# Two accumulated column blocks instead of four at the start of a hybrid decoder layer, its step chains moved, and part of the prefix issued from ScalarE's DMA queue

## The chip, the cores and the metric

One Trainium2 chip, all 8 NeuronCores in one program without communication between them. The time is that of the slowest core, in device microseconds (us). Cores 0 to 3 are one die, 4 to 7 the other.

## The reference

One layer of a hybrid decoder: RMSNorm, one input projection `w_in`, then two head groups in parallel (Mamba-2 SSD heads after a causal convolution of width 4, and sliding-window attention), a common output projection, a cross-attention to 256 memory tokens, a SwiGLU feed-forward block with 5632 hidden columns and a final RMSNorm.

```python
def mixer(h, pos, ssm0, conv0, kbuf, vbuf, lp):
    proj = h @ lp['w_in']
    z, xbc, dt_raw, q, k, v = jnp.split(proj, [s1, s2, s3, s4, s5], axis=-1)
    xbc, conv_new = causal_conv(xbc, conv0, lp['conv_w'], lp['conv_b'])
    dt = jax.nn.softplus((dt_raw + lp['dt_bias']).astype(jnp.float32))
    y, ssm_new = ssd_scan(xs, dt, a, bm, cm, ssm0)
...
def layer(x, pos, ssm0, conv0, kbuf, vbuf, mk, mv, lp):
    mix, ssm_new, conv_new, k_new, v_new = mixer(rmsnorm(x, lp['norm_mix']), ...)
    x = x + mix
    x = x + cross_attn(rmsnorm(x, lp['norm_x']), mk, mv, lp)
    x = x + ffn(rmsnorm(x, lp['norm_ffn']), lp)
```

There are 4 prompts of 2048 tokens and 128 samples of 4 tokens; D is 2048.

## The kernel before, in words

Each core has one half of a prompt (1024 own tokens) and 16 samples (64 tokens). So that no core waits for another, a core also runs the first half of its prompt, the **prefix**, through convolution and state (x, transposed, is `xpt`; its own half is `xot`). All orders are written out by hand: every engine has one list of instructions (`pe_program`, `act_program`, `dve_program`, `pool_program`, `sp_program`), and `at`/`sig` make waits and signals of named marks. A wait holds up all that stands behind it in the list of its engine.

**The start.** SP issues a small load (`nrms`) and then the 16 slices of `xpt`, k = 0 to 15, 512 KB each (L2613). ACT issues the constants (L1384 to L1388; `hvs` comes last). POOL issues the weights `wx0`, which are converted from f32 to bf16 on the way, in 5 transfers, and once DVE has cast slice 12 the blocks 4 to 9 (`wxb`, one 512 KB transfer for each; L2451). DVE casts even slices to `hTp` (L1927), ACT the odd ones (L1393); ACT squares each slice (L1396) and DVE adds the squares up in `acc_p` (L1740). TensorE (`pe_start`, L575) multiplies each slice, as it comes, with the column blocks 0, 1, 2 and half of 3: seven PSUM banks, 7 matmuls of 512 columns for each slice. Bank 7 then takes both sums of squares (L594), the second after ACT has read the first; the rest of block 3 follows. ACT makes 1/rms of them (`rstdB`, logarithm L1330, exponential L1333). ACT waits for the constants at slice 12.

**The units.** Then come 22 units of one block by 1024 tokens (32 matmuls, L561): n = 0 to 9 for the prefix and n = 10 to 21 for the own half (m = n - 10). For each unit DVE takes the two banks away and scales them (`dve_ev`, "cbuf", L1740), ACT does the fourth tap (L1281), DVE the other three (`dve_conv`, L1824), ACT the SiLU (`act_xc`, L1291), TensorE transposes (L639), ACT stores (L1300). `UB` names the bank pair of each unit; a unit waits until the pair's earlier unit is evicted. Between the units of the prefix DVE and ACT cast and square the own half (`OX`, L1851, L1307, L1311). SP issues the own slices after the last `acc_p` addition.

Between the own units stand small chains, under `if m == ...` in `pe_front`, `act_front` and `dve_front`: dt (`pe_dt`, `dve_dt_a`, `act_dt`, `dve_dt_b`), keys and values (`pe_kv`, `act_kv`, `dve_kv`, `pe_ktr`, `dve_kT`), cumulated steps (`pe_steps`, `act_steps_a`, `dve_steps_a`, `act_steps_b`, `dve_steps_b`), the sample blocks (`pe_xs`, `dve_evs`, `pe_xtrs`) and the prefix's state (`pe_prefix_state`). Tag 'p' is the prefix, 'o' the own tokens, 's' the samples. They take PSUM banks in turn from the ring 4 to 7; each bank is waited for by its earlier use. The 's' chains use the same scratch tiles as the 'o' chains (`ta`, `tb`, `tot_sb`). `dve_vl` splits the cumulated steps into three bf16 parts.

**The q stage.** `pe_qstage` computes q in 18 parts, the first in bank 0; after the second it transposes what `dve_vl` wrote (`pe_vl`, L844); from the third on it also transposes a rotated q (`pe_qtr`, L751). `act_qstage` begins with `act_qc` of part 0, after the last `act_xc`. Then come the chunks of SSD and attention, output projection, cross-attention and the feed-forward block; for all of them the start only sets when they begin.

## Time and profile before

| | us |
|---|---|
| median of 3 runs | 1839.14 (1836.31 to 1839.36) |
| the profiled execution | 1839.41 |
| span of its slowest core (core 4) | 1838.4 |
| spans of cores 0, 1, 2, 3 | 1823.5, 1830.1, 1819.6, 1828.7 |
| spans of cores 5, 6, 7 | 1830.8, 1829.2, 1822.0 |
| TensorE busy in core 4's span | 1699.3 |

About 1 us lies around the span. The rows are of core 4. Times count from the start of the span. PE is TensorE's matmuls, DVE VectorE, ACT ScalarE, POOL GpSimd, SP SyncE. PEclk is TensorE's granted clock as a share of 2.4 GHz. DMA queue q1 is SP's, q10 ACT's, q0 POOL's.

### The profile page before, as it was taken

Reading aid. Unit: us, or ns where it says so; the run is one execution under the profiler, and the core shown is the slowest. Engines: PE = TensorE matmul, PEld = TensorE weight load, DVE = VectorE, ACT = ScalarE, POOL = GpSimd, SP = SyncE. Lnnn points to the kernel's source line nnn. Section 1 sums busy time; section 2 is a strip of 40 time slices with the busy share of each in tenths; the row PEclk is TensorE's granted clock in tenths of the full one; section 3 lists DMA queues with packets and bytes.
Section 4 is the critical chain, followed back from the end, with each engine's and each line's share of the span. In section 5 each row is a group of like instructions: output and inputs, shape, how many; then the busy total and the mean of one; then the engine's idle time right before and its main releaser. Section 6 shows DMA issues by size and latency. Waiting matters only on the chain.

```text
span 1838.4 us, 32742 instructions; the slowest of 8 cores (1819.6 to 1838.4 us)
## 1 busy us (share of the span) xinstructions
PE 1699.3 (92%) x12575; PEld 972.1 (53%) x12730; DVE 718.5 (39%) x1259; ACT 514.3 (28%) x772; POOL 358.2 (19%) x479
## 2 busy tenths in 40 slices
PE   4879897989989999879999999999999999999996
PEld 1335553434434445544447844478446744774473
DVE  3895565548882224281112311133112311331137
ACT  3675544258772165261000001000000000001004
POOL 0000232058872101121011101011011201120100
PEclk8989998999988999899999999999999999999998
DMA  8950365033347988962453833447342724362445
GB/s 220 215 116 8 47 92 93 11 81 106 115 116 133 213 166 142 158 96 30 63 75 56 121 49 49 72 69 111 46 70 47 115 47 69 51 112 47 70 92 195
DMA packets 68647, 173.89 MB, mean 95 GB/s; under 512 B 8496, under 2 KB 13360, under 8 KB 66992
## 3 DMA queue, kind: packets, MB, share of 16 engines
q0 software_dynamic: 49488, 111.24, 39.4%
q1 hardware_dynamic: 18000, 60.03, 10.7%
q8 instruction: 106, 1.74, 0.4%
q10 hardware_dynamic: 1008, 0.52, 0.1%
q14 instruction: 45, 0.37, 0.1%
HBM read 263.58 MB, written 21.42 MB: 155 GB/s over the span
## 4 chain that ended last, share of the span: by engine, by line
PE 76%; DVE 9%; issue 6%; DMA 5%; ACT 3%; POOL 1%; SPq 0%; DVEq 0%; ACTq 0%; another core or an unknown queue 0%; POOLq 0%
PE ps L510 60%; PE ps L561 3%; PE ps L730 3%; PE ps L742 3%; DMA wd<-w_down 2%; DVE xr L1824 2%; DMA xr<-xpt 2%; DMA wblk<-cm 1%; DVE ymix L2091 1%; PE ps L525 1%; PE ps L808 1%; PE ps L811 1%; DVE resid L1740 1%; DVE h0f L1740 1%; DVE yA L1740 1%
## 5 line engine op out<-in xcount | busy, mean ns | idle before, releaser
L510 PE MATMUL ps<-mixT,wg 128*128 128x512 bf16 (+1 forms) x2073 | 343.6, 317 | 4.3 <-DVE mixT L1740 2.3
L510 PE MATMUL ps<-mixT,wu 128*128 128x512 bf16 (+1 forms) x2069 | 342.8, 316 | 2.3
L1707 ACT ACTIVATE sg<-ps 128x512 f32<-128x512 f32 (+1 forms) x132 | 62.4, 473 | 865.9 <-PE ps L510 862.3
L1740 DVE TENSOR_TENSOR aT<-sg,ps 128x512 bf16<-128x512 f32 (+1 forms) x132 | 70.2, 532 | 569.9 <-PE ps L510 569.4
L510 PE MATMUL ps<-wd,aT 128*128 128x256 bf16 x2432 | 271.0, 273 | 12.4 <-DMA wd<-w_down 6.1
L510 PEld LDWEIGHTS ps<-wd,aT 128*128 128x128 bf16 x2432 | 235.6, 98 | 40.8 <-issue 13.9
L510 PEld LDWEIGHTS ps<-mixT,wg 128*128 128x128 bf16 x2112 | 161.7, 98 | 169.3 <-issue 4.5
L510 PEld LDWEIGHTS ps<-mixT,wu 128*128 128x128 bf16 x2112 | 161.3, 98 | 165.9
L1740 DVE TENSOR_TENSOR resid<-resid,ps 128x256 f32<-128x256 f32 (+2 forms) x344 | 157.3, 463 | 188.8 <-PE ps L510 186.3
L510 PE MATMUL ps<-wblk,mixT 128*128 128x512 bf16 (+1 forms) x563 | 127.1, 383 | 1.3 <-issue 0.8
L2529 POOL DMA_DIRECT2D wg<-w_gate x88 | 46.9, 552 | 386.1 <-PE ps L510 372.6
L2601 POOL DMA_DIRECT2D wd<-w_down x68 | 36.3, 558 | 383.9 <-PE ps L510 381.4
L510 PEld LDWEIGHTS ps<-wblk,mixT 128*128 128x128 bf16 (+1 forms) x576 | 56.4, 100 | 67.5 <-issue 5.3
L1824 DVE SCALAR_TENSOR_TENSOR xr<-cbuf,cw,xr 128x1024 f32<-128x1024 f32 x66 | 85.2, 1292 | 4.9 <-ACT halo L1283 0.3
L730 PE MATMUL ps<-wq,hT 128*128 128x512 bf16 (+1 forms) x280 | 68.1, 396 | 0.8 <-issue 0.5
L742 PE MATMUL ps<-wz,hT 128*128 128x512 bf16 (+1 forms) x277 | 66.1, 383 | 2.2 <-ACT zs L1456 1.6
L1740 DVE TENSOR_TENSOR resid<-ps,xin 128x512 f32<-128x512 f32 (+1 forms) x36 | 24.4, 688 | 88.9 <-DMA xin<-xo 59.1
L561 PE MATMUL ps<-hTp,wx 128*128 128x512 bf16 x126 | 36.4, 455 | 24.5 <-DMA wx<-w_x 13.0
L561 PE MATMUL ps<-hT,wxb 128*128 128x512 bf16 x249 | 55.2, 379 | 0.4
L561 PE MATMUL ps<-hTp,wxb 128*128 128x512 bf16 x187 | 46.7, 411 | 3.9 <-DVE cbuf L1740 3.7
L2529 POOL DMA_DIRECT2D wu<-w_up x88 | 47.3, 575 | 2.8 <-issue 2.7
L730 PEld LDWEIGHTS ps<-wq,hT 128*128 128x128 bf16 (+1 forms) x288 | 28.5, 103 | 34.3 <-issue 6.8
(381 smaller groups left out, 1928.9 us busy)
## 6 DMA issues: line engine op xcount, KB each, us to landing
wg<-w_gate POOLq DMA_DIRECT2D x88, 256.0 KB, 8.7
wu<-w_up POOLq DMA_DIRECT2D x88, 256.0 KB, 11.9
wd<-w_down POOLq DMA_DIRECT2D x50, 320.0 KB, 7.5
h0f<-sssm SPq DMA_DIRECT2D x16, 512.0 KB, 4.7
s_ssm<-h0f SPq DMA_DIRECT2D x16, 512.0 KB, 2.9
wblk<-w_out POOLq DMA_DIRECT2D x16, 512.0 KB, 14.1
xin<-xo SPq DMA_DIRECT2D x32, 256.0 KB, 10.0
wblk<-cm POOLq DMA_DIRECT2D x16, 512.0 KB, 16.6
```

The source lines that it names most:

```text
L510: i = pe.matmul(out, lhsT=lhs[k], rhs=rhs[k], start=(k == 0), stop=(k == n - 1))
L525: i = pe.transpose(pt[:, k, 0:rows], src[0:rows, kk * 128:(kk + 1) * 128], identb[0:rows, 0:rows])
L561: return pe.matmul(bank(UB[n] + half), lhsT=wcol(cc, k), rhs=src, start=(k == 0), stop=(k == NK - 1))
L730: m = pe.matmul(o, lhsT=own(i)[:, k], rhs=wq[h][:, k], start=(k == 0), stop=(k == NK - 1))
L742: m = pe.matmul(o, lhsT=own(i)[:, k], rhs=wz[h][:, k], start=(k == 0), stop=(k == NK - 1))
L808: pe.matmul(bank(b).rearrange("p (a t) -> p a t", a=4), lhsT=kT[g * 64:(g + 1) * 64, k0 * 128:(k0 + 1) * 128], rhs=rhs, start=True, stop=F ...
L811: pe.matmul(bank(B.of[(nm, j, u)]).rearrange("p (a t) -> p a t", a=4), lhsT=identb, rhs=bc(mb.unsqueeze(1), [128, 4, 128]), start=False, s ...
L1707: act.activation(out=sg[k % 2][:, 0:gsz], in_=bank(B.of[('fg', n, c2, gi)])[:, 0:gsz], func=AF.Silu).then_inc(*sig('act.sg', n, c2, gi))
L1740: dve.tensor_tensor(out=out, in0=in0, in1=in1, op=op).then_inc(*sig(*(mark or ('dve.step',))))
L1824: dve.scalar_tensor_tensor(out=acc, in0=cb[:, k:k + HALF], scalar=cw[:, cc, k:k + 1], in1=acc, op0=ALU.mult, op1=ALU.add).then_inc(*sig(*( ...
L2529: pool.dma_start(out=dst[n % 2][:, k0:k0 + 4], in_=src[n, :, k0:k0 + 4]).then_inc(*sig('%s%d' % (nm, n % 2), n, by=16))
L2601: pool.dma_start(out=wd[m % 2][:, fq:fe, :], in_=w_down[:, d0 + fq * 256:d0 + fe * 256].rearrange("p (f n) -> p f n", n=256)).then_inc(*si ...
```

## The change

- `pe_start` multiplies with the blocks 0 and 1 only: four banks, 4 matmuls a slice. The two sums of squares go to banks 6 and 7, without a wait between them. Blocks 2 and 3 become ordinary units behind them.
- `wx0` has 256 columns in place of 512 and comes in 4 transfers; the blocks 2 to 11 have a tile and a transfer each. POOL issues blocks 2 and 3 when DVE has cast slice 10, and 4 to 9 after slice 12.
- Prefix units rotate over three bank pairs, `(0, 2, 6)`. `UB` of the own units becomes `(2, 0)`; the last unit's pair is banks 0 and 1.
- The sample chains get scratch tiles of their own (`tas`, `tbs`, `tot8`) and move ahead: `dve_dt_a('s')` from m = 6 to 5, right behind `dve_dt_a('o')`; `pe_steps` 'o' and 's' from m = 9 and 10 to 7; ACT's and DVE's steps to m = 7 to 9; `ktr('B')` from m = 8 to 9.
- `dve_vl` moves from behind the last convolution to m = 10 and 11; `dtm` and `dve_xw(8)` from the front of the q stage to its ninth part.
- Slices 1, 3, 5 and 7 of `xpt` are issued by ACT, ahead of the constants, and no more by SP.
- Some marks share a semaphore (`act.ecs`, `pe.dt`, `pe.xtr`).

```diff
+    wx0 = A.put("wx0", [128, NK, 256], BF16)
+    wxb = [None, None] + A.ring("wxb", 10, [128, NK, 128], BF16)
...
-    UB = [0, 2, 4, 6] + [(0, 2)[i % 2] for i in range(18)]
+    UB = [(0, 2, 6)[i % 3] for i in range(10)] + [(2, 0)[i % 2] for i in range(12)]
...
-            for n in range(4):
-                for half in range(1 if n == 3 else 2):
+            for n in range(2):
+                for half in range(2):
                     i = pe_unit_k(n, half, k)
...
         for half in range(2):
-            if half == 1:
-                pe.wait_ge(*at('act.rs', 'ln', 'p', 0))
-            pe.matmul(bank(7), lhsT=onesf, rhs=acc_p[:, half * 512:(half + 1) * 512], start=True, stop=True).then_inc(*sig('pe.ss', 'p', half))
-        pe.wait_ge(*at('act.rs', 'ln', 'p', 1))
-        pe_unit_bank(3, 1)
-        for k in range(NK):
-            i = pe_unit_k(3, 1, k)
-        i.then_inc(*sig('pe.xb', 3))
+            b = pe_bank((6 + half,), ('ss', 'p', half), ('act.rs', 'ln', 'p', half))
+            pe.matmul(bank(b), lhsT=onesf, rhs=acc_p[:, half * 512:(half + 1) * 512], start=True, stop=True).then_inc(*sig('pe.ss', 'p', half))
...
     def act_front():
+        for k in (1, 3, 5, 7):
+            act.dma_start(out=xslot_p[k], in_=xpt[:, k, :]).then_inc(*sig(XSEM[k], 'xp', k, by=16))
...
             if m == 5:
                 dve_dt_a('o', 128, 8)
+                dve_dt_a('s', TS, 1)
...
             if m == 6:
                 dve_dt_b('o', 128, 8, dt_o[:, 0:8, :], dtA_o[:, 0:8, :])
-                dve_dt_a('s', TS, 1)
+                dve_dt_b('s', TS, 1, dt_o[0:TS, 8:9, :], dtA_o[0:TS, 8:9, :])
...
             if m == 10:
                 dve_kv('S')
-                dve_steps_b('o', 8, 128, 0, dt_o[:, 0:8, :])
+                dve_vl(0)
             if m == 11:
-                dve_steps_a('s', 1, TS, 8)
+                dve_vl(1)
                 dve_xss(1)
                 dve_evs(2)
                 dve_kT('S')
...
         dve_conv(NX - 1)
-        dve_steps_b('s', 1, TS, 8, dt_o[0:TS, 8:9, :])
-        dve_vl(0)
-        dve_vl(1)
...
-        pool.wait_ge(*at('dve.acc', 'cv', 12))
-        for cc in range(4, 10):
-            pool.dma_start(out=wxb[cc // 4][:, cc % 4], in_=w_xbc[cc // 4 - 1, :, cc % 4]).then_inc(*sig(XW[cc], 'xw', cc, by=16))
+        for cc in range(2, 10):
+            if cc in (2, 4):
+                pool.wait_ge(*at('dve.acc', 'cv', 8 + cc))
+            pool.dma_start(out=wxb[cc], in_=w_xbc[cc - 2]).then_inc(*sig(XW[cc], 'xw', cc, by=16))
...
-        for k in range(NK):
+        for k in [k for k in range(NK) if k not in (1, 3, 5, 7)]:
             sp.dma_start(out=xslot_p[k], in_=xpt[:, k, :]).then_inc(*sig(XSEM[k], 'xp', k, by=16))
```

## Rows read from the trace of the kernel before

**Rows 1.** The page: busy time and share of the span, by engine

```profile
PE 1699.3 (92%) x12575; PEld 972.1 (53%) x12730; DVE 718.5 (39%) x1259; ACT 514.3 (28%) x772; POOL 358.2 (19%) x479
```

**Rows 2.** Waits, 60 to 400 us: who waited for whom: total, times, longest

```profile
PE ps L844 <- DVE ltok L1903: 9.4, 1, 9.4
...
PE ps L510 <- DVE ta L1740: 6.4, 1, 6.4
```

**Rows 3.** Timeline of DVE, casts of slices 6 and 10: start, duration, [idle before]

```profile
36.84 0.75 DVE L1927 TENSOR_SCALAR hTp<-xph,nrms 128x1024 bf16<-128x1024 f32 x1 [3.73 <-DMA xph<-xpt]
...
44.03 0.75 DVE L1927 TENSOR_SCALAR hTp<-xr,nrms 128x1024 bf16<-128x1024 f32 x1 [0.33 <-DMA xr<-xpt]
```

**Rows 4.** DMA queues, 5 to 15 us: packets, MB, share of 16 engines' time

```profile
q0 software_dynamic: 300, 0.60, 40.7%
```

**Rows 5.** DMA queues, 15 to 25 us

```profile
q0 software_dynamic: 232, 0.86, 53.6%
q1 hardware_dynamic: 234, 0.86, 28.4%
q10 hardware_dynamic: 231, 0.01, 1.6%
```

**Rows 6.** DMA queues, 35 to 48 us

```profile
q1 hardware_dynamic: 1182, 4.30, 97.6%
```

**Rows 7.** DMA queues, 56 to 80 us

```profile
q0 software_dynamic: 638, 2.29, 60.1%
q1 hardware_dynamic: 783, 2.88, 39.1%
```

**Rows 8.** Tile xpx (slices 13 to 15): issue duration ns, first and last start; landing

```profile
L2614 SPq DMA_DIRECT2D xpx<-xpt x3: 1453/4083/4841, 21.7 to 30.7; - x3
...
DMA to landing us min/median/max: 20.3/23.9/26.7
```

**Rows 9.** Windows, 25 to 30 us: PE, PEld, DVE, ACT, POOL, PEclk, DMA, GB/s

```profile
25.00:30.00 5.00, 2.70 (x7) 0.71 (x7) 0.30 (x1) 0.78 (x1) 0.00 (x0) 0.55 0.93 197
```

**Rows 10.** Timeline of PE: start, duration, operation, count, [idle before]

```profile
56.50 1.10 PE L594 MATMUL ps<-xpx,cst 128*128 128x512 f32 x2
...
187.32 3.66 PE L510 MATMUL ps<-wdk,hT 128*128 128x256 bf16 x32
...
219.71 5.45 PE L510 MATMUL ps<-wdk,hT 128*128 128x256 bf16 x32 [6.39 <-DVE ta L1740]
...
264.93 7.08 PE L561 MATMUL ps<-hT,wxb 128*128 128x512 bf16 x31
...
304.89 0.27 PE L751 MATMUL ps<-identb,qbf 64*128 64x64 bf16 x4
```

**Rows 11.** Timeline of DVE: start, duration, operation, count, [idle before]

```profile
61.73 2.36 DVE L1740 TENSOR_TENSOR cbuf<-ps,rstdB 128x1024 f32<-128x1024 f32 x2 [5.24 <-ACT rstdB L1333]
...
136.11 1.92 DVE L1953 TENSOR_REDUCE acc_s<-xr 128x64 f32<-128x1024 f32 x1
...
144.06 1.23 DVE L1740 TENSOR_TENSOR cbuf<-ps,rstdB 128x1024 f32<-128x1024 f32 x1 [5.04 <-ACT rstdB_s L1325]
...
280.79 4.24 DVE L1824 SCALAR_TENSOR_TENSOR xr<-cbuf,cw,xr 128x1024 f32<-128x1024 f32 x3
...
285.77 1.02 DVE L1888 MEMSET vtok<- 128x1152 bf16 x1 [0.19 <-issue]
...
292.34 0.26 DVE L1903 TENSOR_SCALAR ltok<-vtok 128x384 bf16<-128x384 bf16 x1 [0.46 <-DVE vtok L1897]
```

**Rows 12.** Timeline of ACT: start, duration, operation, count, [idle before]

```profile
52.88 1.13 ACT L1393 ACTIVATE hTp<-xpx,nrms 128x1024 bf16<-128x1024 f32 x1
...
137.30 0.16 ACT L1341 ACTIVATE rcol<-ps 128x8 f32<-128x8 f32 x1
140.04 1.28 ACT L1330 ACT_TABLE_LOAD   x1 [2.58 <-PE ps L605]
...
287.37 1.24 ACT L1466 ACTIVATE qbf<-ps,rcol 64x512 bf16<-64x512 f32 x2
```

More of the change, by code:

```diff
@@ L575, in pe_start @@
     def pe_start():
-        for n in range(3):
+        for n in range(2):
             pe_unit_bank(n, 0)
             pe_unit_bank(n, 1)
-        pe_unit_bank(3, 0)
         for k in range(NK):
@@ L583, in pe_start @@
                 pe.wait_ge(*at(XGSEM[XG.index(k)], 'x0', k))
-            for n in range(4):
-                for half in range(1 if n == 3 else 2):
+            for n in range(2):
+                for half in range(2):
                     i = pe_unit_k(n, half, k)
-                if k == NK - 1 and n < 3:
+                if k == NK - 1:
                     i.then_inc(*sig('pe.xb', n))
@@ L669, in pe_front @@
         pe_start()
-        for n in range(4, NX):
+        for n in range(2, NX):
             m = n - NP
@@ L1259, in act_dt @@
     def act_dt(tag, rows, n):
-        t1, t2 = ta[0:rows, 0:n * 16], tb[0:rows, 0:n * 16]
+        t1, t2 = (tas, tbs) if tag == 's' else (ta, tb)
         act.wait_ge(*at('dve.dt', 'dta', tag))
@@ L1265, in act_dt @@
         act.wait_ge(*last('act'))
-        act.activation(out=t2, in_=t2, func=AF.Ln, bias=one_col[0:rows]).then_inc(*sig('act.dtl', tag))
+        act.activation(out=t2, in_=t2, func=AF.Ln, bias=one_col[0:rows]).then_inc(*sig('act.ecs', 'dtl', tag))
     def act_tap(n):
@@ L1328, in act_rstd @@
                 act.wait_ge(*at('pe.ss', tag, half))
-                b = 7 if tag == 'p' else B.of[('ss', tag, half)]
+                b = B.of[('ss', tag, half)]
                 act.activation(out=r[:, half * 512:(half + 1) * 512], in_=bank(b), func=AF.Ln, scale=1.0 / D,
@@ L1367, in act_steps_b @@
         we = wend[0:rows, t0:t0 + n].rearrange("p a b -> p (a b)")
-        act.activation(out=we, in_=we, func=AF.Exp).then_inc(*sig('act.wexp', tag))
+        act.activation(out=we, in_=we, func=AF.Exp).then_inc(*sig('act.ecs', 'wexp', tag))
     def act_kv(tiles):
@@ L1434, in act_front @@
                 act_kv((6, 7))
-                act_dt('s', TS, 1)
                 act_sxc(0)
+            if m == 7:
+                act_steps_a('o', 8, 128, 0)
+                act_steps_a('s', 1, TS, 8)
+            if m == 8:
+                act_steps_b('o', 8, 128, 0)
+                act_steps_b('s', 1, TS, 8)
             if m == 9:
@@ L1757, in dve_dt_a @@
         b = bank(B.of[('dt', tag)])[0:rows, 0:n * 16].rearrange("p (a h) -> p a h", a=n)
-        t1 = ta[0:rows, 0:n * 16].rearrange("p (a h) -> p a h", a=n)
+        t1 = (tas if tag == 's' else ta).rearrange("p (a h) -> p a h", a=n)
         c0 = {'p': 9, 'o': 0, 's': 8}[tag]
@@ L1767, in dve_dt_b @@
     def dve_dt_b(tag, rows, n, dt, dtA):
-        t1 = ta[0:rows, 0:n * 16].rearrange("p (a h) -> p a h", a=n)
-        t2 = tb[0:rows, 0:n * 16].rearrange("p (a h) -> p a h", a=n)
-        dve.wait_ge(*at('act.dtl', tag))
+        t1, t2 = [t.rearrange("p (a h) -> p a h", a=n) for t in ((tas, tbs) if tag == 's' else (ta, tb))]
+        dve.wait_ge(*at('act.ecs', 'dtl', tag))
         dve.tensor_scalar(out=t1, in0=t1, scalar1=0.0, scalar2=None, op0=ALU.max).then_inc(*sig('dve.step'))
@@ L2121, in dve_qstage @@
                 dve.tensor_copy(out=vs_al, in_=v_tok[0:TS, 8, :, 0:64]).then_inc(*sig('dve.sw', 'vsal'))
+            if u == 8:
+                tt(dtm, bc(dtA_o[0:TS, 8, :].unsqueeze(1), [TS, 16, 16]), bc(onehot.unsqueeze(2), [TS, 16, 16]), ALU.mult, 'dve.sm', 'dtm')
+                dve_xw(8)
             if u == 6:
@@ L2459, in pool_front @@
         for cc in (10, 11):
-            pool.dma_start(out=wxb[2][:, cc % 4], in_=w_xbc[1, :, cc % 4]).then_inc(*sig(XW[cc], 'xw', cc, by=16))
+            pool.dma_start(out=wxb[cc], in_=w_xbc[cc - 2]).then_inc(*sig(XW[cc], 'xw', cc, by=16))
         pool_halo(0)
```

72 lines of the change are left out of this document (33 added, 39 removed).

## The prediction

> **What bounds the kernel now.** TensorE is busy for 92% of the span [rows 1]; the change touches only the first 400 us, so I read the waits of that stretch first, then the timelines. Whatever TensorE gains before the q stage, the rest should keep: chunks, projections and feed-forward start their transfers from TensorE's own progress. Three kinds of limit follow each other.
>
> First, to 62 us, the prefix's slices. DVE waited for slices 6 and 10 [rows 3]. The last three are issued from 21.7 to 30.7 and land after 20.3 to 26.7 us, the last therefore at 30.7 + 20.3 = 51.0 [rows 8]. Second, from the first eviction at 61.7 to the reduction of the samples' squares at 136.1 + 1.9 = 138.0 DVE works nearly without a gap [rows 11]; of this stretch only the start can move. Third, from 144 us TensorE leads, and two of its waits stand out: 6.4 us for a small DVE operation on `ta` and 9.4 us for DVE's `ltok` [rows 2].
>
> How the queues share the 16 DMA engines decides the first stretch. From 15 to 25 us the three queues moved 232, 234 and 231 packets [rows 5]: one each in turn, whatever its size. The Trainium skill ("DMA: Bandwidth & Descriptors", Queues, rings and completion order) says the same of a DMA engine, a round robin by packets over the queues that have work; by that rule the trace agrees. A slice is 144 packets (512 KB by 4.30 MB / 1182 [rows 6]), 9 for each engine. A converted weight packet costs 10 us x 16 x 0.536 / 232 = 0.37 us, one of SP's 0.194 us, one of ACT's small constants 0.01 us [rows 5]. Alone a slice takes 13 x 144 / 1182 = 1.6 us [rows 6]; beside weights 24 x 144 / 783 = 4.4 us by packets [rows 7], and by the sum of the two prices 9 x 0.56 = 5.0 us. I take 5.0.
>
> **Part A, the start.** Removed ahead of the slices: half of `wx0`; its packets halve too, to the price of 10 x 16 x 0.407 / 300 = 0.22 us [rows 4]. Added: a second queue with slices. A round is now 0.22 + 0.19 + 0.19 = 0.60 us at full use, 0.70 at the 84% that rows 5 add up to. `wx0`, slices 0 2 4 6 and slices 1 3 5 7 are 36 rounds each, so all eight slices land 22 to 25 us after about 3 us: at 27, where before slice 6 had landed at 36.8 [rows 3]. Slices 8 to 10 then have only constants beside them (1.9 us each): slice 10 at 32.7, before 44.0 [rows 3].
>
> But now the change gives much of this back. POOL issues blocks 2 and 3 at that very cast, and 4 to 9 two slices later. From about 35 us the weights' queue is never empty; slice 12 and the three behind it are 3.4 slices at 5.0 us, so slice 15 lands at 52, before 51.0. ACT, which was late with its cast then (52.9 [rows 12]), is not late now: 52 + 1.1 cast [rows 12] + 1.1 square + 1.2 addition (the `cbuf` operation of the same shape [rows 11]) = 55.5, where the sums of squares began at 56.5 [rows 10]: 0.9 gained. The constants are behind four slices on ACT's queue: seven transfers of 9 packets an engine, 63, which pass turn by turn with SP's last 72; the last one lands 9 rounds ahead of slice 15, at 47. ACT waits there at slice 12 and has the 5 us to catch up: 0, and some 2 us if slice 15 comes early.
>
> The sums of squares: 56.5 to the eviction at 61.7 was 5.2 us [rows 10, 11], with two products of 1.1 us at the full clock. With its bank of its own the second no longer waits for ACT; at the full clock that gives 0.9. But TensorE will have 4 matmuls every 5 us; from 25 to 30 us, with 7 in 5 us, its clock stood at 0.55 [rows 9], at the lower level of 1.2 GHz almost throughout. I take the low clock: both products double, + 2.2, - 0.9: 1.3 lost. Blocks 2 and 3 are moved behind the sums, 2 x 7.1 us [rows 10]; DVE needs block 2 only after two evictions and a convolution, 2.4 + 4.1 us, and so on: hidden with 1 to 2 us to spare; without that cover each us late is a us lost. **A: + 0.9 - 1.3 = - 0.4 gained**, bounds - 6 (slice 15 at 57) and + 9 (weights flow too late to matter, slices at 1.9 us).
>
> A page speaks against the queue part: the Trainium skill ("DMA: Bandwidth & Descriptors", Issuing engines are not separate DMA queues) says that queues share the same engines and interleave. By that sentence the second queue is worth nothing of itself; by the rows' turns it gives the slices 2 of 3 turns. At slice 15 both come out nearly the same, since the early gain is limited by what follows.
>
> **Part B, the own half's 1/rms.** TensorE no longer queues the own sums behind a late unit: with a third bank pair it runs ahead and waits for the 138.0 reduction instead. Then ACT is last: free at 137.3 + 0.2, table load 1.3 at once rather than at 140.04 [rows 12]. That is 2.6 us earlier; TensorE's next unit gains 2.4. **B: 2.4.**
>
> **Part C, own units and q stage.** The 6.4 us wait: a key/value product takes the bank of the samples' dt, released a whole unit later. Released at m = 5, the wait goes, and the product runs in 3.66 instead of 5.45 us [rows 10]: 8.2. What is late next is nothing: DVE's evictions there had waited for TensorE, not the reverse. The moved step matrices cost 1.1 us there and give it back later; the shared semaphores and sample tiles add no instruction, and save two table loads beside other work. So the last unit starts 8.5 ahead: 264.9 [rows 10] becomes 256.4 (on the old clock, without A and B), ends at 263.3.
>
> The 9.4 us wait: `dve_vl` took from 285.8 to 292.6 [rows 11]. Moved, it stands between DVE and the last unit: that unit's eviction comes at 269.5 instead of 263.4. The q stage's first bank is that unit's, so TensorE stands from 267.0 to 270.7. Behind the eviction: convolution 20 (to 274.7), `vl` of the samples 1.6, small copies 0.9, convolution 21 to 281.4, where it ended at 285.0 [rows 11]. So only 3.6 us are gained there, but nothing stands behind it: SiLU 1.1 us, the two q copies 1.2 [rows 12], rotations 2, and TensorE goes on. POOL's sample convolution starts 3.4 us earlier too and ends near 286.6; ACT's SiLU of it 0.6, two copies of `vl` 2.0 and a q copy 0.7, DVE's rotation 1.0, two small copies 0.7 and a transposition 0.3 follow (estimates by operations of the same shapes). The second q transposition, 304.9 before [rows 10], so comes at 291.9. **C: 13.0**, bounds 8.5 (all of the `ltok` wait is replaced) and 17.8 (8.4 and the whole 9.4). `dtm` and `xw8`, 1.6 us, go beside q products in which DVE idles for more than 2 us each: 0, at worst 1.6.
>
> **Sum**: - 0.4 + 2.4 + 13.0 = 15.0. The profiled execution took 1839.4, median 1839.1: 1824.4, and 1824.1 by the median; I say 1824.
>
> **The rivals.**
> 1. *The start gains in full.* If the weights' first packets come late, or take fewer turns, the last slices land at 1.9 us each: slice 15 at 42, `acc_p`, held by ACT's wait for the constants, at 48: A = + 8. 1839 - 8 - 15.4 = 1816. For it: before, weights were issued when slices were nearly done, so no row shows how fast they begin to take turns from a busy SP queue. Against: both were busy in rows 7.
> 2. *The start loses.* Rounds of 0.70 us and a last slice at 57: A = - 6, 1830.
> 3. *The q stage gains little*, because DVE with `vl` inside becomes the bound and TensorE waits twice in place of once: C = 8.5, 1828.
> 4. *Slower than before.* One mechanism: the weights' queue takes more than its turn. Eight transfers of 72 packets an engine x 0.37 = 27 us; if the last four slices wait for all of it, slice 15 lands at 35 + 27 + 7 = 69 and A = - 17: 1841. It decides once slice 15 lands after about 67, and measurably after 71. Against it: the equal turns [rows 5].
> 5. *The change does not remove the waits*, since another old use of the same banks holds them: then 1837. I followed each bank's turn; the released uses are all older.
>
> **How the numbers follow.** Forecast 0.55 (1819 to 1829), rival 1 0.15, rivals 2 and 3 0.2, rival 4 0.05, rival 5 0.05. Range 1813 to 1831, which leaves out rivals 4 and 5 and a start that gains over 10 us. A measurement of this kernel tells 0.2%, 3.7 us, from no change. Faster 0.90, same 0.07 (rival 5 and the near half of rival 4), slower 0.03.
>
> **What would show it.** Right: slice 6 cast near 27, slice 15 near 52, sums of squares near 55.5 with a clock of 0.5; own eviction 10 at 141 plus A; no wait on `ta`, none on `ltok`; a new TensorE wait of about 4 us on `cbuf` before the first q product; chunk stage 15 us earlier. Wrong: slice 15 well before 45 or after 60, evictions 2 and 3 waiting for TensorE, own slices late for DVE, or gains lost again behind the q stage.

## The result and the profile after

The changed kernel takes 1831.2 us (median; 1838.7 for the kernel before on the same chip). Its time is 0.9963 of that before, 95% interval 0.9949 to 0.9978: **faster by 6.8 us, where 15 were forecast**, and just outside the range. Executions in which one half of the chip ran at a visibly lower clock are left out of every ratio here.

The spans of the cores differ by more than the effect, so I read the steps from the start times of a few instructions, as the mean over the eight cores of one profiled execution of each kernel (us):

| mean of eight cores | before | after |
|---|---|---|
| cast of slice 6 / 10 / 12 | 35.2 / 42.0 / 45.3 | 26.7 / 33.6 / 40.1 |
| cast of slice 14 / 15 | 48.9 / 50.8 | 48.8 / 53.8 |
| first sums of squares | 54.4 | 57.4 |
| from the copy of the last 1/rms columns to eviction 10 | 12.4 | 15.2 |
| eviction 10 to the second q transposition | 161.1 | 146.7 |
| second q transposition | 302.4 | 294.1 |
| span | 1827.8 | 1819.2 |

"The copy of the last 1/rms columns" is a small VectorE operation (`nst`) right behind eviction 9. Differences are taken between rounded means and are good to 0.1 us.

Against the prediction's steps: the start (A) lost 3.0 us instead of 0.4; the own half's 1/rms (B) lost 2.8 instead of gaining 2.4; own units and q stage (C) gained 14.4, forecast 13.0. Their sum, 8.6, less 0.3 in the stretches between, is the 8.3 at the second q transposition; the mean span is 8.6 shorter, so what is gained there is kept, as predicted.

The prediction's own rows are of core 4, and that core would have flattered it: in the changed kernel core 4 started its sums at 51.4 us, 4.8 ahead of the next earliest, so there the second q transposition came some 17 us earlier. No step of the forecast knows of such a spread between cores, and with the mean of the eight it drops out in part.

The DMA queues of the slowest core (1) of the changed kernel from 35 to 40 us; columns are packets, MB and the share of the 16 engines' time that the packets took:

```profile
DMA packets 414, 0.79 MB, mean 157 GB/s; under 512 B 225, under 2 KB 225, under 8 KB 414
...
q1 hardware_dynamic: 208, 0.77, 58.1%
q10 hardware_dynamic: 206, 0.01, 2.2%
```

ScalarE's queue (q10) moves hardly a byte, takes every other turn, and both together keep the engines busy for only 60% of the time. Compare the queue of the slices in [rows 6].

VectorE in the same core, start and duration, and in brackets how long it stood idle before and what ended that:

```profile
26.50 0.75 DVE L1922 TENSOR_SCALAR hTp<-xph,nrms 128x1024 bf16<-128x1024 f32 x1 [1.53 <-DMA xph<-xpt]
...
33.16 0.75 DVE L1922 TENSOR_SCALAR hTp<-xr,nrms 128x1024 bf16<-128x1024 f32 x1
...
40.11 0.75 DVE L1922 TENSOR_SCALAR hTp<-xr,nrms 128x1024 bf16<-128x1024 f32 x1 [3.55 <-DMA xr<-xpt]
...
49.87 0.75 DVE L1922 TENSOR_SCALAR hTp<-xpx,nrms 128x1024 bf16<-128x1024 f32 x1 [6.03 <-DMA xpx<-xpt]
...
58.07 1.23 DVE L1736 TENSOR_TENSOR xpx<-xpx,xpx 128x1024 f32<-128x1024 f32 x1 [4.79 <-ACT xpx L1392]
```

These are the casts of slices 6, 10, 12 and 14 and the last addition. Slice 6 comes 10 us earlier than in [rows 3], which are of core 4 (8.5 us in the mean of the cores); slice 12 and all behind it are waited for.

TensorE around the own sums, same core (the answer to [rows 10]):

```profile
124.21 1.01 PE L634 MATMUL ps<-identb,xcb 128*128 128x128 bf16 x8 [3.83 <-ACT xcb L1285]
130.93 3.54 PE L612 MATMUL ps<-cst,rstdB 128*128 128x1 f32 x16 [5.70 <-ACT xs_p L1294]
134.33 9.65 PE L563 MATMUL ps<-hT,wx 128*128 128x512 bf16 x32
143.82 0.61 PE L634 MATMUL ps<-identb,xcb 128*128 128x128 bf16 x8
144.27 1.94 PE L600 MATMUL ps<-acc_a,cst 128*128 128x512 f32 x4
```

and ScalarE, VectorE behind it (the answers to [rows 11, 12]):

```profile
145.43 1.28 ACT L1324 ACT_TABLE_LOAD   x1 [5.11 <-PE ps L600]
```

```profile
138.97 1.91 DVE L1948 TENSOR_REDUCE acc_s<-xr 128x64 f32<-128x1024 f32 x1
...
149.44 1.23 DVE L1736 TENSOR_TENSOR cbuf<-ps,rstdB 128x1024 f32<-128x1024 f32 x1 [7.57 <-ACT rstdB_s L1319]
```

VectorE's reduction ends at 140.9, but the own sums only start at 144.3: TensorE stood for the bank of the prefix's 1/rms products (5.70), and the unit behind that wait took 9.65 us where the others take 7.07. The window of 133 to 144 us shows the clock (the third value from the end: PEclk 0.70, between the levels of 1.2 and 2.4 GHz; the mean of a stretch in which TensorE first stood and then ran the slow unit; at the full level again from 144 us):

```profile
133.00:144.00 11.00, 11.00 (x43) 5.29 (x44) 8.55 (x13) 4.31 (x6) 0.01 (x1) 0.70 0.79 124
144.00:151.00 7.00, 7.00 (x37) 3.45 (x35) 1.56 (x2) 4.34 (x8) 0.68 (x2) 1.00 0.00 0
```

It is not VectorE that comes last, as I had it, but TensorE.

TensorE's waits from 60 to 305 us, the answer to [rows 2]: us in total, times, longest.

```profile
PE ps L612 <- ACT xs_p L1294: 5.7, 1, 5.7
PE ps L724 <- DVE cbuf L1736: 3.9, 1, 3.9
PE ps L634 <- ACT xcb L1285: 3.8, 1, 3.8
PE ps L838 <- DVE Bt L1841: 2.0, 1, 2.0
PE ps L745 <- DVE qbf L1736: 1.0, 1, 1.0
```

The waits on `ta` and `ltok` are gone; in front of the first q product stands the one on `cbuf` that was forecast at 4 us.

### The profile page after: what moved, and what is told of

Same layout as the page of the kernel before. It is cut to its first block, busy times and chain, and to the rows that moved or that the text cites. A ratio compares the mean times of both kernels' runs of the same rounds, so it can differ in the third digit from the quotient of the medians.

```text
span 1826.6 us, 32895 instructions; the slowest of 8 cores (1808.6 to 1826.6 us)
## 1 busy us (share of the span) xinstructions
PE 1709.2 (94%) x12730; PEld 971.5 (53%) x12730; DVE 718.1 (39%) x1259; ACT 507.8 (28%) x768; POOL 358.2 (20%) x480
## 4 chain that ended last, share of the span: by engine, by line
PE 80%; DVE 7%; DMA 5%; issue 4%; ACT 2%; SPq 1%; POOL 1%; DVEq 0%; ACTq 0%; POOLq 0%
PE ps L512 62%; PE ps L563 5%; PE ps L736 3%; PE ps L724 2%; DMA xpx<-xpt 2%; DMA wblk<-cm 1%; DVE xr L1819 1%; DMA wd<-w_down 1%; DVE ymix L2086 1%; PE ps L527 1%; SPq L2611 1%; PE ps L802 1%; PE ps L805 1%; DVE acc_a L1736 1%; DVE h0f L1736 1%
## 5 line engine op out<-in xcount | busy, mean ns | idle before, releaser
L512 PE MATMUL ps<-mixT,wg 128*128 128x512 bf16 (+1 forms) x2112 | 347.7, 318 | 2.1 <-DVE mixT L1736 2.1
L563 PE MATMUL ps<-hT,wxb 128*128 128x512 bf16 x320 | 72.5, 386 | 0.0
L563 PE MATMUL ps<-hTp,wx 128*128 128x512 bf16 x64 | 24.2, 541 | 34.7 <-DMA wx<-w_x 14.9
L563 PE MATMUL ps<-hTp,wxb 128*128 128x512 bf16 x256 | 56.4, 379 | 0.1
L563 PEld LDWEIGHTS ps<-hT,wxb 128*128 128x128 bf16 x320 | 31.5, 99 | 37.1 <-issue 2.4
```

Of the source, the lines that this page charges most:

```text
L512: i = pe.matmul(out, lhsT=lhs[k], rhs=rhs[k], start=(k == 0), stop=(k == n - 1))
L563: return pe.matmul(bank(UB[n] + half), lhsT=wcol(cc, k), rhs=src, start=(k == 0), stop=(k == NK - 1))
```

## The experiments

Each ratio is to the kernel before, timed beside it. Ratios have intervals of 0.13 to 0.35% to either side, so the small ones are told apart by the start times rather than by time. Means over the eight cores of each profiled execution, us:

| kernel | slice 6 | slice 15 | sums | last columns to eviction 10 | sums to prefix state | sums to second q transp. | mean span | ratio |
|---|---|---|---|---|---|---|---|---|
| before | 35.2 | 50.8 | 54.4 | 12.4 | 187.2 | 248.0 | 1827.8 | 1 |
| changed | 26.7 | 53.8 | 57.4 | 15.2 | 181.1 | 236.7 | 1819.2 | 0.9963 |
| e1_one_queue | 30.6 | 47.7 | 51.4 | 14.9 | 182.0 | 237.6 | 1814.8 | 0.9930 |
| e2_hold | 26.9 | 47.0 | 50.6 | 15.2 | 185.5 | 241.1 | 1817.2 | 0.9926 |
| e3_queue_only | 28.2 | 53.2 | 57.4 | 12.0 | 187.0 | 247.6 | 1831.0 | 0.9992 |
| e4_rc | 26.9 | 52.7 | 56.3 | 10.5 | 179.3 | 234.9 | 1819.1 | 0.9918 |
| e5_const_late | 26.7 | 55.7 | 59.4 | 15.1 | 180.1 | 235.8 | 1821.6 | 0.9969 |
| e6_vl_back | 27.0 | 54.8 | 58.4 | 15.2 | 181.0 | 237.5 | 1820.8 | 0.9957 |
| e7_dt_late | 26.9 | 53.6 | 57.2 | 15.0 | 189.6 | 245.9 | 1829.3 | 1.0015 |
| e8_order | 32.5 | 51.7 | 55.3 | 10.5 | 178.8 | 234.4 | 1817.0 | 0.9930 |
| e9_merge | 26.2 | 48.4 | 52.0 | 15.1 | 180.9 | 236.6 | 1815.5 | 0.9930 |
| e10_best | 29.4 | 45.6 | 49.3 | 10.5 | 180.4 | 236.1 | 1812.6 | 0.9913 |
| e12_both_back | 26.1 | 54.1 | 57.8 | 15.0 | 189.3 | 246.9 | 1827.2 | 1.0001 |

How far such means can be trusted, kernels with the same code in a stretch show. The changed kernel, e4, e6, e7 and e12 start alike: slice 6 at 26.1 to 27.0, slice 15 at 52.7 to 54.8, the sums at 56.3 to 58.4. e1 and e8 start alike too, and differ by 4 us, with slice 15 at 47.7 and 51.7: in e1 three cores cast it at 42.1 to 42.8 and five at 49.9 to 51.7, in e8 all eight at 50.8 to 52.6. Why the cores fall into two groups is not known. So a difference at the start counts from about 2 us, and against a kernel with one queue from about 4. Behind the start the means lie closer: with the same code there (changed, e1, e2, e5, e9) eviction 10 to the second q transposition took 146.6 to 147.0 us, and the sums to the second q transposition (without e2) 235.8 to 237.6.

### The start: which part slows the last slices

**The queue part undone** (e1_one_queue), on the changed kernel:

```
-        for k in (1, 3, 5, 7):
-            act.dma_start(out=xslot_p[k], in_=xpt[:, k, :])...
...
-        for k in [k for k in range(NK) if k not in (1, 3, 5, 7)]:
+        for k in range(NK):
             sp.dma_start(out=xslot_p[k], in_=xpt[:, k, :])...
```

> The changed kernel with all sixteen slices of the prefix on SyncE's queue again. Theory 1 (what slows the last slices is the weights' queue beside them, and the second queue is worth nothing of itself, since the bytes ahead of each slice are the same): mean over the cores of the cast of slice 6 26 to 28 us (26.7 changed), of slice 15 53 to 54.5 (53.8), sums of squares 56.5 to 58 (57.4), and the time within 0.2% of the changed kernel's. Rival (the second queue holds something back: the constants behind its four slices, or its slices against SyncE's): slice 15 and the sums come 2 us or more earlier and the time falls by 2 us or more. Rival of the other sign (the second queue carries the start): slice 6 past 31, sums past 60, time up by 3 us.

Measured: slice 6 at 30.6, slice 15 at 47.7, sums at 51.4. Theory 1 falls: with the second queue slice 6 is 3.9 us earlier, and slice 15 6.1 us later (by the start of e8, which is the same code, 5.8 earlier and 2.1 later). For the last slices the rival holds in its sign; its size is 2 to 6 us. The ratio (0.9897 to 0.9964) overlaps that of the changed kernel, so the times alone don't separate the two; the mean span is 4.4 us less.

**The queue part alone** (e3_queue_only), the same two edits the other way on the kernel before:

```
+        for k in (1, 3, 5, 7):
+            act.dma_start(out=xslot_p[k], in_=xpt[:, k, :])...
...
-        for k in range(NK):
+        for k in [k for k in range(NK) if k not in (1, 3, 5, 7)]:
             sp.dma_start(out=xslot_p[k], in_=xpt[:, k, :])...
```

> The kernel before with only the queue part: slices 1, 3, 5 and 7 of the prefix on ScalarE's queue. Theory 1 (bytes ahead decide, not turns): slice 6 cast at 33 to 36 (35.2 before), slice 15 at 50 to 52 (50.8), sums of squares within 1 us of 54.4, time within 0.2% of before. Rival (turns decide: two of three turns for slices instead of one of two): slice 6 at 29 to 31, sums 2 to 4 us earlier, time 2 to 4 us less.

Slice 6 comes at 28.2 (7 us earlier), slice 15 at 53.2 and the sums at 57.4, 3.0 us later than before. Neither expectation had this: slice 6 gains more than either said, and something takes back more than that by slice 15. The time is the same within its interval (0.9992, 0.9962 to 1.0021).

**Weights held back** (e2_hold), on the changed kernel:

```
-            if cc in (2, 4):
-                pool.wait_ge(*at('dve.acc', 'cv', 8 + cc))
+            if cc == 2:
+                pool.wait_ge(*at('dve.acc', 'cv', 14))
+            if cc == 4:
+                pool.wait_ge(*at('dve.acc', 'p', NK - 1))
```

> The changed kernel with the weights of blocks 2 and 3 issued at the cast of slice 14 instead of 10, and those of blocks 4 to 9 at the last addition of the prefix instead of the cast of slice 12. Theory 1 (the last four slices cost 5 us each because weight packets take every other turn): from slice 10 (mean 33.6) on they land at about 1.9 us each, slice 15 cast at 43 to 46 instead of 53.8, sums of squares at 47 to 49 instead of 57.4, and the first eviction near 53, unless the constants hold ScalarE at slice 12. Time 7 to 10 us less than the changed kernel if units 2 and 3 find their weights, which are then due at about 53. Rival (the pace of the last slices has another cause, such as SyncE's issues or buffers that come free late): slice 15 stays past 50 and the time within 2 us. Second rival (the gain is taken by weights that now come late): sums at 48 but evictions 2 and 3 wait for TensorE, and the time falls by less than 4 us.

Slice 15 came at 47.0 and the sums at 50.6, so weights do slow the last slices (by 6.8 us at least, since none of these casts of slice 15 waited for its slice: each followed ScalarE's work on slices 12 to 14, which on six cores had waited 0.9 to 2.8 us for the constants). But slices 10 to 12 still took 6.1 us for two, with no weights issued yet: theory 1 explains only a part. Little of it reaches the end: 2.4 us at the second q transposition (291.7 against 294.1), 2.0 in the mean span, and the interval of the ratio (0.9894 to 0.9959) overlaps that of the changed kernel. From eviction 0 to the copy behind eviction 9 the stretch grew from 69.4 to 74.5 us. Not TensorE but VectorE waited there, for the own half's slices, which now share the engines with weights issued later (core 5, VectorE's waits from 50 to 135 us):

```profile
DVE hT L1846 <- DMA xdk<-xot: 7.0, 1, 7.0
```

**The small packets.** What is left is ScalarE's queue. Its seven transfers of constants are 1008 packets, 63 for each engine; the last four, `hvs`, are 576 of them, of 64 bytes each. In the kernel with one queue they go first, beside slices and weights; core 1 from 10 to 15 us:

```profile
q1 hardware_dynamic: 182, 0.66, 49.3%
q0 software_dynamic: 183, 0.33, 47.7%
q10 hardware_dynamic: 182, 0.02, 3.3%
```

and from 30 to 35 us the slices are alone:

```profile
q1 hardware_dynamic: 479, 1.75, 102.3%
q10 hardware_dynamic: 3, 0.00, 0.0%
```

Three queues: a round is 5 x 16 / 182 = 0.44 us, which the packets of slice (0.22) and weights (0.21) fill; a small packet is free. Alone: 80 / 479 = 0.17 us for a slice packet. But with the small ones only beside the slices, in the changed kernel from 35 to 40 us above, 80 / 206 = 0.39 us for a round: a turn of a packet that is busy for 0.01 us costs 0.22. I had priced it at 0.01.

That is one core and one stretch, and the price is not fixed. With both queues full and in strict turns, the slices' queue moved 231 to 358 packets in the eight cores of the changed kernel from 30 to 35 us (0.35 to 0.22 us a round), and 449 in core 0 of e2_hold (0.18, so 0.01 for the turn, as I had it). What makes the turn dear in one place and not in another the traces do not show.

**The constants late, with one queue** (e5_const_late) was to test this without a second queue for slices:

```
-        for k in (1, 3, 5, 7):
-            act.dma_start(out=xslot_p[k], ...)
-        act.dma_start(out=cst, in_=consts)...
...
             act.activation(out=xslot_p[k], in_=xslot_p[k], func=AF.Square)...
+            if k == 5:
+                act.dma_start(out=cst, in_=consts)...
...
-        for k in [k for k in range(NK) if k not in (1, 3, 5, 7)]:
+        for k in range(NK):
```

> The kernel with one queue (all sixteen slices on SyncE's queue), but with ScalarE's seven small transfers of constants issued behind its square of slice 5 and not at its very start. Theory (the constants' 1008 small packets take turns against slice packets, and each costs an engine some 0.16 to 0.2 us where only one other queue is busy, but almost nothing where two others fill the gap): slice 6 comes as early or earlier than with the constants in front (30.6 mean there), and slices 10 to 15 take 3 to 3.5 us each beside the small packets, slice 15 at 52 to 56 instead of 47.7, as in the changed kernel (53.8), time 3 to 7 us above the kernel with one queue. Rival (what slows the last slices in the changed kernel is the sharing of the slices between two queues, not the constants): slice 15 within 1.5 us of 47.7, or earlier.

Slice 6 at 26.7, slice 15 at 55.7, sums at 59.4: both numbers are near those of the second queue, but only the first for the same reason. Slice 6 comes as early with no second queue, so its gain is the absence of the constants in front, not the slices' second turn. The late number is forecast and yet no proof of the theory. The slices did not slow down: slice 10 to 12 took 1.8 us each, where 3 to 3.5 were expected, and at 40 us core 1 had 78 slice packets to go, where the changed kernel had 333. What came late were the constants themselves, for which ScalarE waits at slice 12, ahead of its casts of 13 and 15; core 1:

```profile
53.10 0.21 ACT L1394 ACTIVATE a_neg<-hvs 128x16 f32<-128x16 f32 x1 [12.66 <-DMA hvs<-hv]
```

On the eight cores this wait took 7.5 to 14.1 us, and the cast of slice 15 followed 3.4 us behind it without a wait for the slice. In the changed kernel the same cast waits for the slice, on all cores; core 1:

```profile
55.81 1.15 ACT L1389 ACTIVATE hTp<-xpx,nrms 128x1024 bf16<-128x1024 f32 x1 [4.04 <-DMA xpx<-xpt]
```

So late constants cost in two ways: by their turns beside the slices, and by ScalarE's wait for them. The second sets the cast of slice 15 here, on seven of eight cores of e3_queue_only, and in part in e2_hold; the first has to be shown by the next kernel, in which, as in the changed one, every last cast waits for its slice.

**Fewer small packets** (e9_merge), on the changed kernel, is the dose:

```
-        for i in range(4):
-            act.dma_start(out=hvs[:, i, :], in_=hv[i].partition_broadcast(128))...
+        act.dma_start(out=hvs.rearrange("p a b -> p (a b)"),
+                      in_=hv.rearrange("a b -> (a b)").partition_broadcast(128))...
```

> The changed kernel with the four transfers of hvs (128 packets of 64 bytes each) made into one (128 packets of 256 bytes): the same bytes in 432 fewer small packets, 27 fewer turns at each engine. Theory (it is the number of small packets beside the last slices that costs, about 0.2 us for each turn where only the slices' queue is busy): slice 15 cast 3 to 5.5 us earlier, at 48 to 51 instead of 53.8, sums of squares at 52 to 54.5, time 2 to 5 us less than the changed kernel. Rival (bytes, or the sharing of the slices between two queues): slice 15 within 1 us of 53.8.

The same bytes in 27 fewer turns at each engine: slice 15 at 48.4, 5.4 us earlier; the sums at 52.0, 5.4 earlier; 27 x 0.22 = 5.9 by the dear rows, less by the cheaper ones. All eight cores cast slice 15 between 46.2 and 50.8, and the five kernels that start like the changed one have means of 52.7 to 54.8, so this is clear of their spread. Nothing behind the sums moved (236.6 us to the second q transposition, 236.7 in the changed kernel), and the gain is in the time (0.9930, 0.9915 to 0.9945; mean span 3.7 us less). With the bytes equal, the number of small packets is the cause (or that of the transfers, which fell with it from four to one).

### The own half's 1/rms

**The transposition earlier** (e4_rc), on the changed kernel:

```
-            if n == 9:
+            if n == 5:
                 pe_rc('p')
...
-            if n == 9:
+            if n == 5:
                 act_rc('p')
```

> The changed kernel with the prefix's 1/rms transposition taken behind block 5 instead of block 9. Theory B (between units 9 and 10 TensorE waits for the bank of this product, which ScalarE frees late, so that unit 10 starts late and at the lower clock and the own sums behind it come after the reduction of the samples' squares): the wait of 5.7 us on the copy to xs_p goes from in front of unit 10, the gap from the copy of the last 1/rms columns to eviction 10 falls from 15.2 us (mean of the cores) to 9.5 to 12, time 3 to 5 us less than the changed kernel. Rival (another wait of the same length takes its place, such as the own slices' casts for unit 10, or the reduction stays last and nothing changes): gap 13.5 us or more, time within 2 us.

The gap fell from 15.2 to 10.5 us, on every core, as theory B had it. But only 1.8 us of the 4.7 were left at the prefix state (kernels of the same code lie between 180.1 and 182.0 there), and the mean span is that of the changed kernel (1819.1, 1819.2), so the ratio (0.9887 to 0.9949) is not to be read as more. TensorE, core 1:

```profile
126.18 7.07 PE L563 MATMUL ps<-hT,wx 128*128 128x512 bf16 x32
133.09 0.61 PE L634 MATMUL ps<-identb,xcb 128*128 128x128 bf16 x8
133.53 1.94 PE L600 MATMUL ps<-acc_a,cst 128*128 128x512 f32 x4
140.42 0.66 PE L604 MATMUL ps<-acc_s,cst 128*128 128x64 f32 x2 [4.95 <-DVE acc_s L1948]
140.87 9.67 PE L563 MATMUL ps<-hT,wx 128*128 128x512 bf16 x32
```

This is what the prediction had drawn for the changed kernel: unit 10 at full speed, then a wait for the reduction. The idle stretch is now in front of unit 11, which pays for it with 9.67 instead of 7.07 us, at a granted clock of 0.72 from 141 to 150 us:

```profile
141.00:150.00 9.00, 9.00 (x32) 3.54 (x31) 5.14 (x5) 6.08 (x10) 0.68 (x2) 0.72 0.12 35
```

**The samples' sum behind unit 11** (e8_order), with one queue and the earlier transposition as well:

```
     def pe_ss_own():
...
+    def pe_ss_samples():
         pe.wait_ge(*at('dve.acc', 's'))
...
             if m == 1:
+                pe_ss_samples()
                 rsel['r'] = (4, 5, 6, 7)
```

> Three edits on the changed kernel: one queue for the slices, the prefix's 1/rms transposition behind block 5, and the sum of the samples' squares (for which TensorE waited 5.0 us with the transposition moved, and ran unit 11 at the lower clock in 9.7 instead of 7.1 us) behind unit 11 instead of ahead of it. Theory B (TensorE leads from here on, so that every us it saves at the own sums comes through to the q stage): no wait over 1 us at the samples' sum, unit 11 in 7.1 us; prefix state 173 to 176 us behind the first sums (179.3 with the transposition moved alone, 181.1 in the changed kernel); first sums at 51.4; time 8 to 13 us under the changed kernel, about 1818. Rival (VectorE is the bound of the own units once TensorE is 5 us further ahead, so that banks come free late): prefix state at 178 or more behind the sums, time 1820 to 1825.

The wait went, and another came: 178.8 us from the sums to the prefix state, against 179.3. The rival holds. (The time says little here: in this run slice 6 came at 31.8 to 33.3 us on all cores, 1.9 later than in e1_one_queue in the mean, before any of the edits but the queue's could act.) TensorE's waits, core 1:

```profile
PE ps L636 <- ACT xs_p L1297: 7.7, 2, 4.8
```

Banks that ScalarE frees with its copies to `xs_p` are last now. TensorE does not lead this stretch as freely as I had written; it is 5 us from the next bound.

### Own units and q stage

**`vtok` and `ltok` last again** (e6_vl_back):

```
-                dve_vl(0)
...
-                dve_vl(1)
...
         dve_conv(NX - 1)
+        dve_vl(0)
+        dve_vl(1)
```

> The changed kernel with the operations on vtok and ltok back at the end of VectorE's front, behind the last convolution. By the prediction's step C: TensorE's wait on ltok comes back with some 9 us and the one on cbuf ahead of the first q product (3.9) goes, so that the second q transposition comes 4 to 6 us later against the first sums of squares (236.7 us behind them in the changed kernel, mean of the cores, 248.0 before); time 4 to 6 us above the changed kernel. Rival (the moved operations only shift VectorE's own end, and the wait on ltok would be short once the sample chain is early): 1 us or less.

0.8 us at the second q transposition (237.5 against 236.7; 0.6 counted from eviction 10), the rival's side, and hardly more than kernels of the same code differ by. The wait on `ltok` does return, and as much goes; core 1:

```profile
PE ps L838 <- DVE ltok L1898: 7.9, 1, 7.9
...
PE ps L838 <- DVE Bt L1841: 0.4, 1, 0.4
```

7.9 + 0.4 us here against 3.9 + 2.0 + 1.0 on `cbuf`, `Bt` and `qbf`, and 0.5 on `csL`, 7.4 in all, in the changed kernel. Moving `vl` traded one wait for four.

**The samples' step-size chain a unit later** (e7_dt_late): `act_dt('s')`, `dve_dt_a('s')`, `dve_dt_b('s')` one own unit later, `pe_steps('s')` and what hangs on it at m = 10, 11 and behind the last convolution:

```
             if m == 5:
                 act_dt('o', 128, 8)
-                act_dt('s', TS, 1)
...
             if m == 6:
                 act_kv((6, 7))
+                act_dt('s', TS, 1)
...
-                dve_dt_a('s', TS, 1)
...
-                dve_dt_b('s', TS, 1, ...)
+                dve_dt_a('s', TS, 1)
```

> The changed kernel with the samples' step-size chain again a unit later on VectorE and ScalarE, and their step matrices at the old place, so that the bank of the samples' dt comes free a unit later. By the prediction's step C: TensorE's wait of about 6.4 us on ta comes back ahead of a key/value product, which then runs at the lower clock in 5.4 instead of 3.7 us, so that the prefix state's products come 7 to 8.5 us later against the first sums of squares (181.1 us behind them in the changed kernel), and the second q transposition 4 to 8 us later. Time 4 to 8 us above the changed kernel. Rival (another use takes that bank now, or VectorE is last anyway): under 2 us.

8.5 us at the prefix state, which stands ahead of the moved step matrices, and 9.2 at the second q transposition, and the whole gain is gone from the time (1.0015). The wait is back where [rows 2] had it; core 1:

```profile
PE ps L512 <- DVE tas L1739: 6.4, 1, 6.4
```

**Both** (e12_both_back), the edits of the last two together:

```
+        dve_steps_b('s', 1, TS, 8, dt_o[0:TS, 8:9, :])
+        dve_vl(0)
+        dve_vl(1)
```

> The changed kernel with both sample edits undone: the step-size chain a unit later and the operations on vtok and ltok at the end. Alone, the first cost 9.2 us at the second q transposition and the second 0.8. Theory (the two overlap: one late chain holds the q stage until both are early, as the kernel before with its 248.0 us from the first sums to the second q transposition suggests, 250.8 with the 2.8 us that the own sums lost): 248 to 252 us, 4 to 5 us more than the sum of the single undoings. Rival (they add, and the rest of step C's 14 us comes from the other banks or the moved step matrices of the own tiles): 245.5 to 247.5.

246.9 us: 10.2 above the changed kernel, 9.2 + 0.8 within 0.2. As far as the spread lets one see, they add; the rival holds. The kernel before, with the 2.8 us that B lost, would stand at 250.8, so some 4 us of step C's gain belong to none of these two, but to what else the diff does there: the third pair of banks, the own tiles' step matrices and the key transposition at other places. Which of them, I have not tried.

### Together

**A version without the faults** (e10_best): one queue (as e1), the transposition behind block 5 (as e4), `hvs` in one transfer (as e9).

```
-        for k in (1, 3, 5, 7):
-            act.dma_start(out=xslot_p[k], ...)
...
-            if n == 9:
+            if n == 5:
                 pe_rc('p')
...
+        act.dma_start(out=hvs.rearrange("p a b -> p (a b)"), ...)
```

> The changed kernel with three edits: one queue for the slices, the transfers of hvs in one, and the prefix's 1/rms transposition behind block 5. Sums of the single parts: first sums of squares at 49 to 52 (51.4 with one queue), gap to eviction 10 10.5 us, prefix state 179.3 behind the sums, so second q transposition at 284 to 287 (294.1 changed), mean span of the cores 1811 to 1814, time 5 to 9 us less than the changed kernel. Rival (with constants beside the first slices and a third queue busy, fewer small packets gain nothing, and cores differ by chance of their DMA more than by these edits): time 1824 to 1829.

Sums at 49.3, gap 10.5, second q transposition at 285.4, mean span 1812.6, all inside the forecast; only the prefix state is later, at 180.4. The ratio is 0.9913 (0.9895 to 0.9931), faster than both kernels: 16 us under the kernel before, 9 under the changed one (median 1821.8, the kernel before beside it 1836.6). 8.1 us of the mean start of the sums come from the queue and the packets (57.4 to 49.3); the 6.0 of one queue alone and the 5.4 of the packets alone do not add. Of the earlier transposition 0.6 us are left at the second q transposition (236.1 against 236.7), which is within the spread.

**Weights of blocks 4 to 9 two slices later** (e11_best_hold), on that version:

```
-                pool.wait_ge(*at('dve.acc', 'cv', 8 + cc))
+                pool.wait_ge(*at('dve.acc', 'cv', {2: 10, 4: 14}[cc]))
```

> The same three edits, and the weights of blocks 4 to 9 issued at the cast of slice 14 instead of 12. If weights beside the last slices still cost something there, slices 14 and 15 come 1 to 2 us earlier and the time falls by 1 to 2 us more; if the own half's first slices then come late for VectorE, as with the longer hold, the stretch from the first eviction to the ninth grows by more than 1 us (69.4 changed, 74.5 with the longer hold) and the time is the same or more.

Ratio 0.9909 (0.9888 to 0.9930): no difference to see. In its profiled execution TensorE of cores 4 and 5 was granted some 0.7 to 0.8 of its clock from 60 to 230 us; on the other six slice 15 is cast at 45.9, the sums start at 49.6 and the second q transposition at 284.7, with 70.0 us from first to ninth eviction. That decides nothing at this size.

## Why the prediction was wrong, point by point

**The reading of before** held: three stretches with a limit each, the two waits, and that what is gained ahead of the q stage stays (8.3 us there, 8.6 in the mean span). Eviction 0 to the copy behind eviction 9 took 69.2 us before and 69.4 after: VectorE's stretch, as read.

**Step A, - 0.4, measured - 3.0** (sums 54.4 to 57.4). Most of this miss is the base it was counted from. The forecast starts from core 4, whose sums began at 56.5, 2.1 us behind the mean of the eight. In its own times it had the sums at 55.5 and the first eviction at 62.1; the means are 57.4 and 62.8. The other part is in the terms.

The first terms held: slice 6 forecast at 27, cast at 26.7; slice 10 at 32.7, cast at 33.6; that slice 6 owes this to the constants' place and not to a second turn, e5_const_late shows. Slice 12, about 37 by the forecast's pace, was cast at 40.1. Two terms failed. "Slices 8 to 10 then have only constants beside them (1.9 us each)" is the price of a small turn: slices 8 and 10 still came at VectorE's own pace, but from slice 10 to 12 it was 3.3 us a slice. I took the busy time of the small packet (0.01 us, from a window with three full queues) for the cost of its turn; beside one queue that cost is up to 0.22 us (core 1, 35 to 40 us). The turns themselves were counted right: the constants were to land at 47, and ScalarE got them at 46.2 in core 1, after 4.2 us of waiting that I had costed at 0:

```profile
  DMA hvs<-hv: 4.2, 1
```

The second term has the other sign: "from about 35 us the weights' queue is never empty". Issued from 34.4 us, their first packets ran after 41 (the same core, 41 to 42 us):

```profile
q0 software_dynamic: 2, 0.01, 4.0%
```

So three slices met them, at 4.6 us each (13.7 us from slice 12 to 15), near the 5.0 forecast (by whole packets; for the tail, see below). This was the condition of rival 1, and a part of its gain was there to have: with the packets merged, slice 15 came at 48.4 and the sums at 52.0, 2.4 us ahead of the kernel before. For the sums the forecast took 1.3 us off for the low clock, which did not show: sums to first eviction took 5.3 us before, 5.4 after.

Slice 6 comes at 26.7 us with the slices on two queues, and at 26.7 on one with the constants out of the way (e5_const_late): splitting the slices themselves brought nothing there. The Trainium skill ("DMA: Bandwidth & Descriptors", Issuing engines are not separate DMA queues) says that queues share the engines and interleave, and by that rule the runs agree. The turns were equal, 208 against 206 packets above. The Trainium skill ("DMA: Bandwidth & Descriptors", Queues, rings and completion order) has each engine go round its queues packet by packet, and by that rule the trace agrees. The turns were right, their price was not.

**Step B, + 2.4, measured - 2.8**: here the mechanism itself was wrong. "With a third bank pair it runs ahead and waits for the 138.0 reduction instead" looked only at the banks of the units. The kernel before already had, as its largest wait from 60 to 400 us, one for the other ring; core 4:

```profile
PE ps L639 <- ACT xs_p L1300: 12.0, 2, 9.0
```

The prediction does not count it. The prefix's 1/rms product ahead of unit 10 takes its bank from the ring of banks 4 and 5, which ScalarE frees late; running ahead made that an idle of 5.7 us and a unit at the lower clock. The own sums began 2.9 us behind the reduction in the mean, where they had begun 0.2 behind it before. With the product moved (e4_rc), TensorE did what was forecast and the gap was 10.5: 1.9 us under the mean of before and 2.6 under core 4's 13.1, from which 2.4 had been forecast.

**Step C, + 13.0, measured + 14.4**, inside its bounds; but its split was not. Forecast: 8.2 for the `ta` wait, 4.8 for `vl`. Measured: 9.2 for the chain that holds that bank, 0.8 at most for `vl`, some 4 for other parts. The argument of rival 3, that VectorE with `vl` inside makes TensorE wait instead, was right for `vl`; its price was not, because another 4 us came from elsewhere, from which edit is open. The total was right by luck, its parts were not.

**Rivals.** Rival 4's mechanism (weights take more than their turn) is not there: from 44 to 48 us core 1 moved 143 packets of weights and 120 of slices. Rival 2 had the start at - 6 from slower rounds; its direction came true by another cause. None of the five named the small packets, and the lower bound of A, - 6, did hold the - 3.0; B had no bound below 0 at all, and that is the step that put the time out of the range: of the missing 6.7 us at the second q transposition 5.2 are its, 2.6 A's (2.1 of them the base of core 4), 0.3 lie between the steps, and C gave 1.4 back.

## What to carry to other kernels

Price a transfer beside others by its turns, not by its bytes or its packets' busy time, and take the price from the stretch in question: here it ran from 0.01 to 0.22 us. Follow also who waits for the transfer itself. Send constants made of many small packets where other queues fill the gaps, merged if they can be. When one ring of banks is widened so that an engine runs ahead, follow every other ring that it then meets, and give "it now waits for X" a bound on the losing side. A large wait that goes away in the trace is worth only what does not come back in smaller ones: undo each edit alone before crediting it. A row of one core is a poor base where the cores differ by 5 us, and a right number can come from another wait: look at what ended it.

## What the runs showed of the hardware

**The gap in a turn.** A packet of under 512 bytes, busy for 0.01 us, cost a DMA engine up to about 0.22 us when its queue alternated with just one other (rounds of 0.39 us against 0.17 alone; 0.18 to 0.35 in other cores and stretches), and next to nothing in a stretch with two others full (rounds of 0.44 us, of which 0.43 are the two large packets). What the engine does in that gap the traces do not show.

**Late first packets.** Converting transfers issued by GpSimd at 34.4 us had their first packets some 7 us later in core 1 of the changed kernel and 5 us later in core 4, while slices and constants were on the engines; in core 4 of e10_best, issued at 36.6, they ran within 1.4 us. The reason is open.

**The tail of the last slice.** Core 1 of the changed kernel from 50 to 52, 52 to 54 and 54 to 56 us, slices (q1):

```profile
q1 hardware_dynamic: 16, 0.04, 9.1%
```

```profile
q1 hardware_dynamic: 2, 0.01, 4.0%
```

```profile
q1 hardware_dynamic: 4, 0.01, 1.6%
```

By 50 us nearly all packets of the slices had passed, but the cast of slice 15 waited until 55.8 for the last 22 of them. Spread evenly over 16 engines they would be done in two rounds of 0.56 us (an estimate by the prices of [rows 5]), so a few engines must still have had many of them. An estimate by mean packets, such as mine, leaves that tail out.
